# Layer norm of a convolution branch finished token-major, with the transposition moved from TensorE to DMA

**Profiler page.** How to read it: one execution, slowest core, us unless ns; L and a number is a source line. 1 busy time by engine, 2 the same in 40 slices (tenths; PEclk the granted TensorE clock), 3 DMA queues, 4 the chain that set the end, 5 groups by cost and what they waited for, 6 DMA issues and landing times.

```text
span 277.9 us, 4607 instructions; the slowest of 8 cores (274.9 to 277.9 us)
## 1 busy us (share of the span) xinstructions
PE 256.3 (92%) x1768; PEld 140.5 (51%) x1768; DVE 177.1 (64%) x288; ACT 153.7 (55%) x271; POOL 57.4 (21%) x106
## 2 busy tenths in 40 slices
PE   4389998879999999999999799999999999999991
PEld 1178457547644454444666454545544544454440
DVE  1551255166399999999976564357573765657883
ACT  1455278767822468753299826825706542354374
POOL 0325633284400010006000002102201210121231
PEclk9999999997999999999999999999999999999997
DMA  5999999500399873539995019031426543445235
GB/s 105 332 302 326 338 303 341 180 0 4 91 135 193 194 126 114 77 114 195 132 144 114 0 38 343 21 132 75 151 78 226 170 143 143 164 157 212 92 151 226
DMA packets 23096, 44.37 MB, mean 160 GB/s; under 512 B 9665, under 2 KB 13377, under 8 KB 22946
## 3 DMA queue, kind: packets, MB, share of 16 engines
q1 hardware_dynamic: 21298, 38.90, 45.1%
q0 software_dynamic: 1488, 4.85, 10.9%
q10 hardware_dynamic: 288, 0.33, 0.3%
HBM read 38.00 MB, written 10.93 MB: 176 GB/s over the span
## 4 chain that ended last, share of the span: by engine, by line
PE 75%; DMA 8%; ACT 5%; DVE 3%; POOL 3%; issue 2%; SPq 2%; ACTq 0%; DVEq 0%
PE PS L50 75%; DMA STG<-w_in 5%; DMA VS<-cconv 3%; POOL STAT L50 3%; SPq L50 2%; DVE XR L50 2%; ACT HT L50 1%; ACT JUNKB L50 1%; ACT LNOT L50 1%; DVE HG L50 1%; ACT HG L50 1%; DVE XH L50 1%; POOL VS L50 0%; ACT WT L50 0%; ACT XF L50 0%
## 5 line engine op out<-in xcount | busy, mean ns | idle before, releaser
L50 PE MATMUL PS<-HT,WIN 128*128 128x512 bf16 (+1 forms) x832 | 148.3, 334 | 3.1 <-ACT HT L50 1.8
L50 PEld LDWEIGHTS PS<-HT,WIN 128*128 128x128 bf16 x832 | 71.8, 100 | 67.4 <-ACT HT L50 2.6
L50 ACT ACTIVATE JUNKB<-XR 128x1024 bf16<-128x1024 f32 (+1 forms) x20 | 17.7, 886 | 46.6 <-DVE XR L50 46.6
L50 POOL TENSOR_SCALAR STAT<-STAT 128x1 f32<-128x1 f32 (+2 forms) x34 | 12.8, 376 | 104.5 <-ACT JUNKB L50 73.3
L50 DVE TENSOR_TENSOR XR<-PS,XR 128x512 f32<-128x512 f32 x32 | 22.0, 688 | 19.2 <-PE PS L50 19.1
L50 ACT ACTIVATE WT<-WTAB,PP 128x384 bf16<-128x384 f32 x64 | 33.8, 604 | 0.0
L50 PE MATMUL PS<-WOUT,PL 128*128 128x512 bf16 x128 | 32.9, 379 | 0.0
L50 PE MATMUL PS<-WOUT,MIXC 128*128 128x512 bf16 x128 | 32.8, 379 | 0.0
L50 DVE SCALAR_TENSOR_TENSOR HG<-XA,STAT,GB 128x1024 bf16<-128x1024 f32 x16 | 20.5, 1284 | 15.2 <-POOL STAT L50 15.0
L50 ACT ACTIVATE HT<-PS 128x1024 bf16<-128x1024 bf16 x16 | 16.4, 1023 | 11.3 <-PE PS L50 11.3
L50 ACT ACTIVATE HG<-XA 128x1024 bf16<-128x1024 f32 x16 | 16.9, 1054 | 10.3 <-DMA XA<-xp 8.6
(11 more groups left out here) (104 smaller groups left out, 266.5 us busy)
## 6 DMA issues: line engine op xcount, KB each, us to landing
XA<-xp SPq DMA_DIRECT2D x16, 512.0 KB, 15.8
XR<-xp SPq DMA_DIRECT2D x16, 512.0 KB, 3.4
STG<-w_in SPq DMA_DIRECT2D x12, 512.0 KB, 17.0
yp<-XR SPq DMA_DIRECT2D x12, 512.0 KB, 2.7
vdram<-VST SPq DMA_DIRECT2D x4, 520.0 KB, 4.1
VS<-vdram SPq DMA_DIRECT2D x4, 520.0 KB, 5.5
WIN<-w_in POOLq DMA_DIRECT2D x2, 1024.0 KB, 20.5
WOUT<-w_out POOLq DMA_DIRECT2D x1, 2048.0 KB, 20.0
```

The costliest lines, as they stand in the source:

```text
L50: ins = fn(*args, **kw)
```

**Old kernel.**

| | before |
|---|---|
| time, median of 3 runs | 277.8 us (277.72 to 278.41) |
| profiled execution, its own time | 278.99 us |
| its span on the slowest core | 277.9 us (cores 274.9 to 277.9) |
| TensorE matmul busy | 256.3 us (92%) |
| VectorE busy | 177.1 us (64%) |
| ScalarE busy | 153.7 us (55%) |
| GpSimd busy | 57.4 us (21%) |
| chain that ended last | TensorE 75%, DMA 8%, ScalarE 5% |

**Reference program.**

```python
def mixer_layer(x, pool_hist, conv_hist, ...):
    h = rms_norm(x, norm_g)
    proj = jnp.einsum('btd,de->bte', h, w_in)            # 1024 -> 2560
    u, g_pool, v_a, v_b, g_conv = jnp.split(proj, ...)
    pool_out = jax.nn.silu(g_pool) * pooled(u)           # head group A
    v = v_a * jax.nn.sigmoid(v_b)                        # head group B
    c = causal_dwconv(v_ext, dw_w, dw_b)                 # 31 taps, 512 channels
    c = jax.nn.silu(layer_norm(c, ln_g, ln_b))           # over the 512 channels
    c = jnp.einsum('btc,ce->bte', c, pw_w) + pw_b        # 512 -> 512
    conv_out = jax.nn.silu(g_conv) * c
    y = x + jnp.einsum('bte,ed->btd', jnp.concatenate([pool_out, conv_out], -1), w_out)
    return y, ...
# after the layer: rms_norm(y, final_g)
```

**Patch.** VectorE now finishes the norm in two passes per phase, in place in CO: (CO - mean) * ln_g, then * inverse root + ln_b, with ln_g and ln_b broadcast to all partitions (LGB, LBB). ScalarE writes Silu of it to LNB in bf16 (four slots), and the SyncE queue issues one DMA transpose per phase from LNB into its quarter of LNOT. `act_cz`, `pe_lno`, `act_lno` and the group's mean-times-root product are gone; the 32 sample rows keep the old way. The tables LN_AT and LT_AT set after which phase of the output loop which tile's norm and transpose stand in the engines' programs.

```diff
+LN_AT = {0: (6, 7), 2: (8,), 3: (9, 10), 4: (11,), 6: (12,), 7: (13, 14), 8: (15,)}
+LT_AT = {3: (8, 9, 10), 4: (11,), 6: (12,), 7: (13, 14), 8: (15,)}
...
+        LGB, z = at(z, "LGB", (128, 512), F32)
+        LNB = at(o - 4096, "LNB", (128, 4, 512), BF16)[0]
+        LBB, z = at(z, "LBB", (128, 512), F32)
...
-        def pe_lno(q):
-            for c in range(4):
-                b = bank(('lt', q, c))
-                for pq in range(4):
-                    pe.wait_ge(cz, 4 * q + pq)
-                    ins = pe.run(nc.tensor.transpose, out=PSB_[b][:, pq * 128:(pq + 1) * 128],
-                                 in_=CO[:, 4 * q + pq, c * 128:(c + 1) * 128], identity=ID32[:])
-                done(ins, ('lt', q, c))
...
-                        pe.wait_ge(lnot, (q, c))
+                        for pq in range(4):
+                            pe.wait_ge(d_lt[pq], 4 * q + pq)
...
-        def act_cz(p):
-            act.wait_ge(nmr, p // 4)
-            cz.inc(act.run(nc.scalar.activation, out=CO[:, p, :], in_=CO[:, p, :], func=AF.Identity,
-                           scale=RLN[:, p:p + 1], bias=NMR[:, p:p + 1]), p)
+        def act_lnb(p):
+            act.wait_ge(mixp, gp_order[-1])
+            act.wait_ge(lny, p)
+            if p >= 4:
+                act.wait_ge(d_lt[p % 4], p - 4)
+            lnb.inc(act.run(nc.scalar.activation, out=LNB[:, p % 4, :], in_=CO[:, p, :], func=AF.Silu), p)
...
+        def dve_lny(p):
+            dve.wait_ge(d_lg, 0)
+            dve.wait_ge(mv, p // 4)
+            lnc.inc(dve.run(nc.vector.scalar_tensor_tensor, out=CO[:, p, :], in0=CO[:, p, :], scalar=MV[:, p, 0:1],
+                            in1=LGB[:], op0=ALU.subtract, op1=ALU.mult), p)
+            dve.wait_ge(lnpow, p // 4)
+            dve.wait_ge(d_lb, 0)
+            dve.wait_ge(lnc, p)
+            lny.inc(dve.run(nc.vector.scalar_tensor_tensor, out=CO[:, p, :], in0=CO[:, p, :], scalar=RLN[:, p:p + 1],
+                            in1=LBB[:], op0=ALU.mult, op1=ALU.add), p)
...
             dve_ln_stats(0)
+            for p in range(4):
+                dve_lny(p)
+            dve_ln_stats(1)
             dve_ln_h()
-            dve_ln_stats(1)
+            dve_lny(4)
+            dve_lny(5)
             dve_mixc(0)
...
+        def sp_lt(p):
+            if p < 4:
+                sp.wait_ge(mixp, gp_order[-1])
+            else:
+                landed(sp, ('pw', p // 4 - 1, 3))
+            sp.wait_ge(lnb, p)
+            d_lt[p % 4].inc(sp.run(nc.sync.dma_start_transpose, out=LNOT[:, :, p % 4 * 128:p % 4 * 128 + 128],
+                                   in_=LNB[:, p % 4, :]), p)
...
+            d_lb.inc(sp.run(nc.sync.dma_start, out=LBB[:], in_=rows_d[2:3, :].partition_broadcast(128)), 0)
             d_fg.inc(sp.run(nc.sync.dma_start, out=FGB[:], in_=fg_d.partition_broadcast(128)), 0)
-            for p in range(6):
+            for p in range(4):
                 sp_xr(p)
+            for p in range(4):
+                sp_lt(p)
+            sp_xr(4)
+            sp_xr(5)
+            for p in range(4, 8):
+                sp_lt(p)
             for p in range(NPH - 4):
                 sp_y(p)
                 if p + 6 < NPH:
                     sp_xr(p + 6)
...
+                for i in LT_AT.get(p, ()):
+                    sp_lt(i)
```

More of the change, by code:

```diff
@@ L98, in emit_program @@
     ng_d = din("norm_g", (1, 1024))
-    rows_d = din("rows", (1, 512))
+    rows_d = din("rows", (3, 512))
     wt_d = din("wtab", (NCHUNK, 128, 384))
@@ L255, in emit_program @@
         d_gp, d_gc, d_pmw, d_pww, d_wout = [sig("d_" + n, 16) for n in ("gp", "gc", "pmw", "pww", "wout")]
-        d_cpool, d_cconv, d_dwb, d_fg = [sig("d_" + n, 16) for n in ("cpool", "cconv", "dwb", "fg")]
+        d_cpool, d_cconv, d_dwb, d_lg, d_lb, d_fg = [
+            sig("d_" + n, 16) for n in ("cpool", "cconv", "dwb", "lg", "lb", "fg")]
+        d_lt = [sig("d_lt%d" % s, 16) for s in range(4)]
         d_wtab = [sig("d_wtab%d" % s, 16) for s in range(4)]
@@ L271, in emit_program @@
             sig(n) for n in ("wt", "state", "co", "bns", "mv", "lneps", "lnpow", "nmr")]
-        cz, lnzh, lnot, lnoth, sgc, mixc, mixch = [
-            sig(n) for n in ("cz", "lnzh", "lnot", "lnoth", "sgc", "mixc", "mixch")]
+        lnc, lny, lnb, lnzh, lnoth, sgc, mixc, mixch = [
+            sig(n) for n in ("lnc", "lny", "lnb", "lnzh", "lnoth", "sgc", "mixc", "mixch")]
         xadd, osq, oeps, ors, osum, oscale, yscale, xfin = [
@@ L289, in taken @@
                 return (mixch, key[1]) if key[0] == 'h' else (mixc, key)
-            return {'u': u, 'vb': th, 'va': vst, 'gp': sgp, 'pm': mixp, 'cv': co, 'lt': lnot, 'gc': sgc,
+            return {'u': u, 'vb': th, 'va': vst, 'gp': sgp, 'pm': mixp, 'cv': co, 'gc': sgc,
                     'o': xadd}[kind], key
@@ L582, in tensor_program @@
                 pe_gc(1, m)
-            pe_lno(0)
             pe_gc(1, 3)
@@ L595, in tensor_program @@
                     pe_pw('h')
-                if pq == 1 and q < 3:
-                    pe_lno(q + 1)
                 if pq == 2 and q < 3:
@@ L722, in act_lnz_h @@
             lnzh.inc(ins, 0)
[L724 to L734, removed]
         def act_lno_h():
@@ L855, in scalar_program @@
                     act_wt(c_, (j,))
-            for m in range(4):
+            for m in range(3):
                 act_sgc(0, m)
-            for p in range(4):
-                act_cz(p)
+            act_lnb(0)
+            act_sgc(0, 3)
+            act_lnb(1)
+            act_lnb(2)
+            act_sgc(1, 0)
+            act_lnb(3)
+            act_sgc(1, 1)
+            act_sgc(1, 2)
             act_lnz_h()
-            for m in range(3):
-                act_sgc(1, m)
-            act_lno(0)
             act_sgc(1, 3)
-            for p in range(4, 7):
-                act_cz(p)
+            act_lnb(4)
+            act_lnb(5)
             for p in range(NPH - 4):
@@ L873, in scalar_program @@
                     act_lno_h()
[L874 to L881, removed]
+                for i in LN_AT.get(p, ()):
+                    act_lnb(i)
                 if p == 7:
@@ L1080, in dve_ln_stats @@
             dve_ln_eps(q)
-            dve_ln_nmr(q)
         def dve_ln_h():
@@ L1219, in vector_program @@
                     dve_ln_stats(q + 2)
+                for i in LN_AT.get(p, ()):
+                    dve_lny(i)
                 if p == 7:
@@ L1330, in gpsimd_program @@
             d_wout.inc(pool.run(nc.gpsimd.dma_start, out=WOUT[:], in_=wout_d), 0)
-            for q in (0, 'h', 1):
+            for q in (0, 1, 'h'):
                 pool_ln_pow(q)
@@ L1421, in sync_program @@
             d_dwb.inc(sp.run(nc.sync.dma_start, out=DWB[:], in_=rows_d[0:1, :].partition_broadcast(128)), 0)
+            d_lg.inc(sp.run(nc.sync.dma_start, out=LGB[:], in_=rows_d[1:2, :].partition_broadcast(128)), 0)
             sp_shuffle(3)
@@ L1544 @@
         norm_g=np.ascontiguousarray(np.asarray(inp['norm_g'], np.float32).reshape(1, 1024)),
-        rows=np.ascontiguousarray(np.stack([np.asarray(inp[n][0], np.float32) for n in ('dw_b',)])),
+        rows=np.ascontiguousarray(np.stack([np.asarray(inp[n][0], np.float32) for n in ('dw_b', 'ln_g', 'ln_b')])),
         wtab=_wtab(inp['dw_w'][0]),
```

**Estimate beforehand.** From 159.5 us on TensorE was taken to set the end. 277.8 less 7.0 (transposes) plus 2.2 (late first group) plus 1.0 (VectorE crowding) gave 274.0 us; predicted 274.2 us, range 271.5 to 282.5, faster 0.63.

**Outcome.** The kernel now needs 4.5% more time.

The kernel became slower: 291.72 us median (288.86 to 294.04) against 278.11 us (277.72 to 278.46); the ratio is 1.0453, 95% interval 1.0397 to 1.0509. Medians are over all executions; the ratios leave out the few in a slower state of the chip (here the one of 294.04 us). The profiled execution took 288.86 us.

The account below looks back on a forecast made before the run.

Parts of the forecast that it names:

- what TensorE gives up: Ahead of the four groups' pointwise matmuls: four groups of sixteen fp32 transposes leave TensorE, 1.75 us each, 7.0 us saved.
- the price of VectorE's passes at the start: First group: VectorE's added passes, 1.3 to 1.4 us a tile, make MIXC late and give back 2.2 us.
- VectorE crowding the additions: Output stage: an allowance of 1 us for VectorE's added work crowding the additions.
- later groups have time: Groups after the first: VectorE, busy 17.1 of 27 us, gains about 7 and still has time.
- the transposes' price: Sixteen new DMA transposes, 2 to 3 us each; the first group's last lands at 177 to 179, TensorE wants LNOT at 177.
- The strongest way to the other side: First group: transposes of about 5 us run one after another, LNOT 13 us late, about 284 us; slower overall got 0.29.

**Why the prediction was wrong.**

The forecast was 274.2 us (271.5 to 282.5; its sum gives 274.0), faster; the kernel took 291.7 us against 278.1 us. What made it slower is that TensorE stood waiting for the DMA transposes, 13.4 us on the profiled core, mostly because they were issued behind stores and loads in one queue.

**Right: what TensorE gives up.** Four groups of sixteen fp32 transposes at 1.75 us each were to go, 7.0 us. They went, and the kernel that had the whole change, but with plain copies for the transposes and a TensorE that waited for none of them, took 273.85 us against 278.73 us, 4.9 us less.

**Right: the price of VectorE's passes at the start.** The forecast gave back 2.2 us because MIXC of the first group, the gated result that the output matmuls read, would come late. A pass took 0.74 to 0.75 us where 0.65 had been taken. In that same kernel TensorE waits 1.5 us in four pieces for MIXC, and the first output matmuls end 0.8 us later after the convolution's last matmuls than in the kernel before, where 0.5 us had been forecast. A further 1 us for VectorE crowding the additions was not seen: after the first group TensorE waited for nothing from VectorE. These three terms come to 3.8 us gained, and 4.9 us were measured.

**Wrong: "later groups have time".** This was the step that failed. It was judged by VectorE's busy share alone (17.1 of 27 us), and VectorE did have the time: the third group's norm was ready 8.5 us before TensorE wanted it, the fourth's 2.9 us. But the norm now reaches TensorE through the SyncE queue, which works in order and also issues each phase's store and a load that waits for an earlier store to land; the forecast had no term for a place in that queue. The last transposes of the third and fourth group were issued 8.0 and 4.7 us after their source, ScalarE's Silu, was written, and TensorE stood 3.6 and 5.6 us. **This order is the main cause of the loss.** With plain copies in the very places of the transposes the kernel took 288.1 us, with the same copies moved ahead of store and load 274.9 us: 13 us by order alone, and within about 1 us of the kernel that waits for no transfer. The changed kernel's own second group bears it out for the transposes: they stand ahead of the first store, the last was issued within 0.1 us of its Silu's end, and TensorE didn't wait.

**Wrong, in a smaller part: the transposes' price.** They were taken at 2 to 3 us each, and the first group's last was to land at most 2 us after TensorE wanted it. With no load ahead they land in 2.4 to 2.5 us, so that was right; beside the residual loads they took 5.0 to 8.8 us on the profiled core, and TensorE stood 4.2 us. Copies without transposition were as slow there (up to 10.0 us) and landed in 2.3 to 3.2 us ahead of the loads, so this delay is likely mostly the loads'. Against copies in the same places the transposes made the kernel 291.7 instead of 288.1 us, about 3.6 us. Part of it is likely their issue, 1.2 us instead of 0.5 us: three in a row held the queue for 3.75 us instead of 1.77 us, and the store behind them, and the load behind that, and the fourth transpose behind all; the third group's stall was 3.4 to 4.8 us over the cores instead of 2.3 to 3.7 us. The Trainium skill, "VectorE: DVE Perf Modes", section "The three transpose paths", lists 1309 ns for a 128x128 block in bf16 by DMA and 390 ns by TensorE. The trace agrees that TensorE is the cheaper path: four blocks in one transfer took 2.4 us at best, sixteen fp32 blocks on TensorE 1.75 us.

**Not in the sum at all: the clock.** The waits cost more than themselves. After idling 3.6 to 5.6 us TensorE took 4.9 to 6.2 us for matmuls that otherwise take 3.6 us, with a granted clock of 0.57 to 0.73 over those stretches: 5.6 us over the three groups on the profiled core. It isn't so after every wait: on another core of the same execution the first group's matmuls took 3.6 us after a wait of 3.8 us. The Trainium skill, "TensorE: Matmul & The Clock Gate", part 1, has two levels for the array, 1.2 GHz when idle and 2.4 GHz when busy; the single matmul's 634 ns in place of 380 ns agrees with the lower one being in force.

**The strongest way to the other side** had the direction and TensorE stalled for LNOT, by 13 us, where 13.4 us were measured. That agreement is luck: it put the stall at the first group and into the transposes' own duration, and in the trace 9.2 of the 13.4 us are in the third and fourth group and are waiting in a queue. Its 284 us were too few, since it had no slow matmuls behind the stalls.

**Summed as shares of the time before:** everything but the waits for the transfers is -1.8% (the kernel without them, ratio 0.9821); waiting for plain copies in the old order adds 5.1 points (1.0328); transposes instead of copies add 1.3 points (1.0453). Moving the copies ahead in the output loop takes 4.7 of the 5.1 points away (0.9855). With the copies in pieces and the first group's also ahead of the residual loads it is 0.9793; the intervals of these two (0.9820 to 0.9890, 0.9761 to 0.9825) overlap, so the times alone don't show a gain by the second step. The first group's stall does: 0 to 4.8 us from core to core behind those loads, at most 0.7 us ahead of them.

**Open:** the transposes themselves were not run in the better order in the third and fourth group, nor ahead of the residual loads. From the trace, a transpose with no load ahead lands in 2.4 us, a copy in pieces in 2.3 us, and the copy of the fourth group was 0.4 us early; so an estimate is that the last stall would nearly go. What their longer issue would still cost in that order was not measured.

**What to carry to other kernels.**

When work moves from a compute engine to a DMA, it joins a queue that runs in order: look for what stands ahead of it there and what that waits for, above all loads that wait for a store to land before a buffer may be reused, and put the transfer that a busy engine waits for ahead of them. Compare, group by group, when a transfer's source is ready with when it is issued: here the second and the third group had the same 8.4 to 8.5 us of slack, and only the one whose transfers stood behind stores and loads was late. And price a stall of the engine that sets the end with its slow restart, as far as the trace shows one.

**What the runs showed of the hardware.**

- A DMA transpose of 128x512 bf16 in SBUF took 1.17 to 1.27 us to issue on the SyncE queue and 2.4 to 2.5 us to land where no load was ahead (second group, eight cores). A plain copy of the same bytes took at the median 0.47 us and 2.0 us in whole rows, 0.59 us and 2.3 us in pieces of 256 bytes.
- Sixteen transposes went with 8,448 more packets under 512 bytes than sixteen copies in whole rows in the same kernel (18,401 against 9,953), 528 for 128 KB; the copies in pieces of 256 bytes went with 8,192 more (18,145).
- A transfer of 128 KB behind 2 MB of loads landed in 2 to 10 us, whether as a transpose, in whole rows or in pieces, and TensorE's wait for it differed from core to core by up to 4.8 us in one execution, the same program on each. Ahead of the loads the pieces landed in 2.3 to 3.2 us on all cores.
- Small waits can go with a lower clock too, and not on every core: in the kernel without waits for transfers all eight cores had the same four waits for MIXC, 1.5 us in all, and in the stretch from 183 to 186 us the granted clock was 0.52 to 0.73 on four of them and 1.00 on the other four.
